# Key norm scale applied to the query side, bias table in one rounded pass, and a new order of loads in a conditioned attention and PEER layer

**Profiler page.** How to read it: one execution, slowest core, us unless ns; L and a number is a source line. 1 busy time by engine, 2 the same in 40 slices (tenths; PEclk the granted TensorE clock), 3 DMA queues, 4 the chain that set the end, 5 groups by cost and what they waited for, 6 DMA issues and landing times.

```text
span 435.7 us, 4135 instructions; the slowest of 8 cores (411.4 to 435.7 us)
## 1 busy us (share of the span) xinstructions
PE 313.1 (72%) x1536; PEld 193.5 (44%) x1536; DVE 232.5 (53%) x543; ACT 93.1 (21%) x199; POOL 76.0 (17%) x106
## 2 busy tenths in 40 slices
PE   0799999999999589999889568532545515345644
PEld 0365544869889589863669226100111101101111
DVE  2185522555786153765553478469533785343553
ACT  3532221723713301532240020011000110000002
POOL 4100001000000000100063303323333213333000
PEclk9999999999999955999975768878786678866756
DMA  6986999666026999689649999999999999999991
GB/s 142 321 287 226 284 324 347 226 200 220 2 68 232 286 335 340 211 291 323 244 153 290 322 339 338 337 345 338 338 323 302 335 330 343 330 338 335 338 365 53
DMA packets 17190, 120.94 MB, mean 278 GB/s; under 512 B 2388, under 2 KB 2772, under 8 KB 3602
## 3 DMA queue, kind: packets, MB, share of 16 engines
q0 software_dynamic: 11600, 83.98, 56.8%
q1 hardware_dynamic: 4832, 36.22, 26.2%
q10 hardware_dynamic: 738, 0.48, 0.6%
HBM read 120.41 MB, written 0.26 MB: 277 GB/s over the span
## 4 chain that ended last, share of the span: by engine, by line
PE 43%; DMA 40%; DVE 10%; issue 2%; ACT 2%; POOL 2%; SPq 1%; DVEq 0%; POOLq 0%
DMA uv_rows<-in_peer_uv,ids 34%; PE ps L953 6%; PE ps L1228 5%; PE ps L940 4%; PE ps L941 4%; PE ps L942 4%; PE ps L962 4%; PE ps L1006 3%; DMA xr<-in_x_in 3%; PE ps L1058 3%; DVE uv_rows L901 3%; DMA a_raw<-in_w_ada 3%; PE ps L985 2%; PE ps L1142 2%; PE ps L1081 2%
## 5 line engine op out<-in xcount | busy, mean ns | idle before, releaser
L1228 PE MATMUL ps<-uv_rows,diag 128*64 128x512 f32 x256 | 88.9, 857 | 91.9 <-DVE diag L913 91.9
L901 DVE CUSTOM_DVE_ANT_0 uv_rows<-uv_rows,ps 128x1024 f32<-128x1024 f32 x64 | 77.4, 1220 | 83.6 <-DMA uv_rows<-in_peer_uv,ids 83.5
L1228 PEld LDWEIGHTS ps<-uv_rows,diag 128*64 128x64 f32 x256 | 23.8, 197 | 154.8 <-DVE diag L913 107.6
L371 POOL DMA_INDIRECT uv_rows<-in_peer_uv,ids x64 | 60.4, 944 | 157.9 <-PE ps L1228 114.0
L632 DVE CUSTOM_DVE_ANT_0 a_raw<-a_raw,silu_row 128x1024 f32<-128x1024 f32 x48 | 56.5, 1219 | 24.0 <-DMA a_raw<-in_w_ada 24.0
L571 ACT ACTIVATE act_sb<-dots 128x4 f32<-128x4 f32 (+2 forms) x19 | 3.9, 205 | 170.9 <-DVE dots L901 170.9
L355 POOL DMA_DIRECT2D a_raw<-in_w_ada x16 | 8.5, 532 | 168.2 <-DVE mod_sum L632 113.2
L953 PE MATMUL ps<-table_sb,relb_rows 33*128 33x512 f32 x32 | 30.2, 1097 | 0.0
L1188 PEld LDWEIGHTS ps<-h,w_pq 128*128 128x128 f32 x192 | 28.2, 239 | 1.6 <-issue 1.6
L1188 PE MATMUL ps<-h,w_pq 128*128 128x64 f32 x192 | 28.4, 323 | 0.0
L940 PE MATMUL ps<-xt_hi,qw_hi 128*128 128x512 f32 (+3 forms) x64 | 21.4, 335 | 0.6 <-DVE qw_lo L700 0.6
(11 more groups left out here) (240 smaller groups left out, 446.5 us busy)
## 6 DMA issues: line engine op xcount, KB each, us to landing
a_raw<-in_w_ada POOLq DMA_DIRECT2D x16, 1024.0 KB, 8.8
a_raw<-in_w_ada SPq DMA_DIRECT2D x8, 1024.0 KB, 7.4
w_pq<-in_w_pq SPq DMA_DIRECT2D x4, 2048.0 KB, 17.7
wo_sb<-in_w_o SPq DMA_DIRECT2D x4, 1024.0 KB, 15.0
xr<-in_x_in SPq DMA_DIRECT2D x4, 512.0 KB, 12.8
wq_diff<-in_w_q SPq DMA_DIRECT2D x2, 1024.0 KB, 12.6
wk_diff<-in_w_k SPq DMA_DIRECT2D x2, 1024.0 KB, 18.2
wq_fox<-in_w_q SPq DMA_DIRECT2D x2, 1024.0 KB, 22.7
```

Of the source, the lines that this page charges most:

```text
L371: pool.indirect_dma_start(uv_rows[:, n % UV_SLOTS, :], None, peer_uv, bass.IndirectOffsetOnAxis(ap=ids[:, n:n + 1], axis=0)).then_inc(uv_l ...
L901: V.tensor_tensor_reduce(uv_rows[:, slot, 0:D], uv_rows[:, slot, 0:D], ps[:, 5:7, :].rearrange("p a n -> p (a n)"), 1.0, 0.0, ALU.mult, AL ...
L1228: done = mm(ps[half * OWN:(half + 1) * OWN, 0, :], diag[:, g % DIAGS, e, :], uv_rows[:, slot, D + half * HALF:D + (half + 1) * HALF], star ...
```

**Old kernel.**

| what | value |
|---|---|
| time, median of 3 runs | 433.69 us (428.5 to 434.26) |
| time of the profiled execution | 437.45 us |
| its span on the slowest core (core 7) | 435.7 us |
| spans of the 8 cores | 411.4 to 435.7 us |
| TensorE busy | 313.1 us (72%) |
| VectorE busy | 232.5 us (53%) |
| ScalarE busy | 93.1 us (21%) |
| DMA | 120.94 MB, mean 278 GB/s |
| chain of waits by engine | TensorE 43%, DMA 40%, VectorE 10% |

**Computes.**

```python
mod = silu(c) @ w_ada + b_ada
sh1, sc1, gt1, sh2, sc2, gt2 = split(mod, 6)
h = rmsnorm(x, g_pre_mix) * (1.0 + sc1) + sh1
qd, kd, vd, qf, kf, vf, fl = split(h @ w_in)
# 4 differential heads, two maps each, T5 relative-position bias
s_d = q_blk @ kd.T * scale + rel_bias[t5_bucket(dist)]
p_diff = softmax(s_d)[map 0] - lam * softmax(s_d)[map 1]
o_d = rmsnorm(p_diff @ vd, g_subln) * (1.0 - lambda_init)
# 8 forgetting heads, bias from the cumulated log_sigmoid(fl + b_f)
s_f = qf_blk @ kf.T * scale + cum_q - cum_k
o_f = softmax(s_f) @ vf
x = x + gt1 * rmsnorm(concat(o_d, o_f) @ w_o, g_post_mix)
h = rmsnorm(x, g_pre_ffn) * (1.0 + sc2) + sh2
# PEER: 8 heads, each takes the 16 best of 128 x 128 experts
q = h @ w_pq
a = gelu(peer_u[ids] . h)
x = x + gt2 * rmsnorm(sum(gate * a * peer_v[ids]), g_post_ffn)
```

**Modification.** The scale of the first norm (`mod[:, 1]`) no longer goes into `xt` but into the high and low copies of `qw`, and into the forget weights. The turned slices of x therefore wait for no w_ada unit, and go through four banks. `qw` is made slice by slice of the width (8 groups with 4 head pairs each in one bank) and no longer pair by pair. The T5 bias is 16 matmuls of a 97-row table in f32r, whose rows 64 to 96 hold the low part of rel_bias; they run after all slices of x, and the result is kept as a high and a low part, added in two f32r matmuls for each pass. The forget weights come with the vector load. The query weights are asked for after six w_ada units, ahead of the last two; the key weights are cut by columns. Later tiles of w_ada are taken by VectorE at other places, and w_v, w_o, w_pq and the PEER keys at other waits.

```diff
@@ loads, SyncE @@
-            for a in range(ADA1):
...
-            for g in range(2):
...
-            sp.wait_ge(qw_mm, 2 * PAIRS)
+            for a in range(ADA1 - 2):
+                load_ada(a)
+            load_q(0)
+            for a in range(ADA1 - 2, ADA1):
+                load_ada(a)
+            load_k(0)
+            load_q(1)
+            load_k(1)
+
+            sp.wait_ge(qw_mm, KD)
             sp.dma_start(wv_diff[:, :, :], w_v[0]).then_inc(wv_loaded[0], 16)
-            sp.wait_ge(q_rows_mm, 2)
             sp.dma_start(wv_fox[:, :, :], w_v[1]).then_inc(wv_loaded[1], 16)
...
+            sp.wait_ge(qw_mm, 2 * KD)
+            load_o(0)
             sp.wait_ge(scores_mm, PASSES)
-            for i in range(1, 4):
-                sp.dma_start(wo_sb[:, 2 * i:2 * i + 2, :], w_o[:, 2 * i:2 * i + 2, :]).then_inc(wo_loaded[i], 16)
+            load_o(2)
+            load_o(3)
+            sp.dma_start(w_pq0[:, :, :, :], w_pq[0]).then_inc(pq_loaded[0], 16)
             sp.wait_ge(g_mm, KD // 2)
-            sp.dma_start(wo_sb[:, 0:2, :], w_o[:, 0:2, :]).then_inc(wo_loaded[0], 16)
-            sp.dma_start(w_pq0[:, :, :, :], w_pq[0]).then_inc(pq_loaded[0], 16)
+            load_o(1)
+            sp.wait_ge(turned, PASSES)
+            sp.dma_start(keys_sb[:, :, :], keys).then_inc(keys_loaded, 16)
@@ ScalarE @@
-            for k in range(KD):
+            def keys_high(k):
+                act.wait_ge(xt_mm, k + 1)
+                act.activation(xt_hi[:, k, :], ps[:, 2 + k % 4, :], ACT.Copy).then_inc(xt_hi_done, 1)
+
+            def first_mods(k):
...
-                act.wait_ge(xt_mm, k + 1)
-                act.activation(xt_hi[:, k, :], ps[:, 2 + k % 2, :], ACT.Copy, scale=mod[:, 1, k:k + 1]).then_inc(xt_hi_done, 1)
...
+            for k in range(4):
+                keys_high(2 * k)
+                keys_high(2 * k + 1)
+                first_mods(k)
+            for k in range(4, KD - 1):
+                first_mods(k)
             act.wait_ge(bias_mm, 1)
-            act.activation(bias[:, :], ps[:, 6, :], ACT.Copy).then_inc(bias_ready, 1)
+            act.activation(bias_hi[:, :], ps[:, 6, :], ACT.Copy).then_inc(bias_hi_done, 1)
+            first_mods(KD - 1)
...
+                for k in range(KD):
+                    act.wait_ge(qw_mm, KD * g + k + 1)
+                    act.activation(qw_hi[:, k, :, :].rearrange("p b c -> p (b c)"), ps[:, qw_bank(k), :], ACT.Copy,
+                                   scale=mod[:, 1, k:k + 1]).then_inc(qw_hi_done, 1)
@@ VectorE @@
-            for k in range(1, KD):
+            for k in range(KD):
                 ada_tiles(2)
-                xt_low(k - 1)
-            xt_low(KD - 1)
+                if k < 4:
+                    xt_low(2 * k)
+                    xt_low(2 * k + 1)
...
+            for k in range(KD):
+                qw_low(0, k)
             forget_abs()
-            qw_low(0)
+            ada_tiles(2)
...
+            ada_tiles(1)
+            spread_sums(2)
             row_max(3)
-            spread_sums(2)
             spread_sums(3)
-            qw_low(1)
+            for k in range(KD):
+                qw_low(1, k)
+                if k % 2 == 1:
+                    ada_tiles(1)
...
-            ada_tiles(6)
+            ada_tiles(9)
             mod_out(2)
+            mod_out(3)
+            mod_out(4)
             for n in range(TT, PASSES):
                 probs_low(n)
-            ada_tiles(8)
-            mod_out(3)
+            ada_tiles(3)
...
-            ada_tiles(3)
-            mod_out(4)
...
-            ada_tiles(8)
+            ada_tiles(5)
             mod_out(5)
@@ TensorE @@
-                if k >= 2:
-                    pe.wait_ge(xt_lo_done, k - 1)
+                if k >= 4:
+                    pe.wait_ge(xt_lo_done, k - 3)
...
             for k in range(KD):
                 keys_turned(k)
-                if k < KD - 1:
-                    for r in range(2 * k + 2, 2 * k + 4):
-                        bias_rows(r)
+            pe.wait_ge(table_ready, 1)
+            pe.wait_ge(relb_rows_ready, 2 * N_DIFF)
+            for r in range(BLK):
+                done = mm(ps[:, 6, :], relb_rows[:, r, :], table_r[:, CORES * r:CORES * r + T], start=(r == 0), stop=(r == BLK - 1))
+            done.then_inc(bias_mm, 1)
...
-                    mm(dst, ident[:, :], bias[:, T - width:], start=True, stop=False, skip_group_check=True)
+                    pe.wait_ge(bias_lo_done, 1)
+                    pe.wait_ge(table_ready, 2)
+                    mm(dst, ident_r[:, :], bias_hi[:, T - width:], start=True, stop=False, skip_group_check=True)
+                    mm(dst, ident_r[:, :], bias_lo[:, T - width:], start=False, stop=False, skip_group_check=True)
```

More of the change, by code:

```diff
@@ L42 @@
 FL_LOW_ROW = 32
+BIAS_LOW_ROW = 64
+BIAS_ROWS = BIAS_LOW_ROW + 33
 A_SLOTS, UV_SLOTS = 3, 11
@@ L86, in bucket_table @@
             table[min(large, N_BUCKETS - 1), m] = 1.0
+    table[BIAS_LOW_ROW:BIAS_LOW_ROW + N_BUCKETS] = table[0:N_BUCKETS]
     return table
@@ L104, in head_rows, with build_layer @@
     return np.repeat(np.eye(FOX_HEADS, dtype=np.float32), BLK, axis=1)
-def build_layer(nc, x_in, xo_in, vecs, lams, b_f, rel_bias, table, mask_in, places_in, heads_in, own_in, w_fl, keys,
+def build_layer(nc, x_in, xo_in, vecs, lams, b_f, rel_bias, table, mask_in, places_in, heads_in, own_in, keys,
                 w_ada, w_q, w_k, w_v, w_o, w_pq, peer_uv, out):
@@ L166, in build_layer @@
             [(0, "product", [P, D], F32), (4 * KB, "diag", [P, DIAGS, max(GROUPS), OWN], F32), (8 * KB, "gate2", [P, HALF], F32),
[L167 removed]
+             (10 * KB, "x1_rows", [P, HALF], F32), (12 * KB + 512, "keys_sb", [P, 2, P], F32)])
         gate1_spread = probs[:, 0:D].rearrange("p (a n) -> p a n", a=2)
[L171 removed]
+        xn_hi, xn_lo, h_own, q_rows, bias_hi, fl, wfl_gained, wfl_hi_lo, bias_lo, ident_r, xr, w_pq1, w_pq2 = region(
             "rows", 32 * KB,
             [(0, "xn_hi", [P, TT, D], F32R), (16 * KB, "xn_lo", [P, TT, D], F32R)],
[L174 to L176 removed]
+            [(0, "h_own", [P, KD, OWN], F32), (2 * KB, "q_rows", [P, HALF], F32), (4 * KB, "bias_hi", [P, T], F32R),
+             (6 * KB, "fl", [FOX_HEADS, 2, T], F32), (10 * KB, "wfl_gained", [P, KD, FOX_HEADS], F32),
+             (10 * KB + 256, "wfl_hi_lo", [P, KD, FL_LOW_ROW + FOX_HEADS], F32R), (12 * KB, "bias_lo", [P, T], F32R),
+             (14 * KB, "ident_r", [P, P], F32R), (16 * KB, "xr", [P, TT, D], F32)],
             [(0, "w_pq1", [P, KD, 4, P], F32), (16 * KB, "w_pq2", [P, KD, 4, P], F32)])
         wfl_hi, wfl_lo = wfl_hi_lo[:, :, 0:FOX_HEADS], wfl_hi_lo[:, :, FL_LOW_ROW:]
[L181 removed]
+        wfl_sb = vec[:, W_FL:].rearrange("p (k h) -> p k h", h=FOX_HEADS)
+        (silu_spread, square, table_sb, relb_rows, rstd_diag_x, lam_row, lam_prod, relb, relb_hl, table_r,
          xt_hi, xt_lo, wq_diff, wk_diff, wq_fox, wk_fox, qw_hi, qw_lo,
[L183 removed]
+         gt_diff, gt_fox, o_raw, o_sq, o_rstd, o_t, wv_diff, wv_fox, pt_fox_hi, pt_fox_lo, pt_diff_hi, pt_diff_lo,
          wo_sb, w_pq0,
@@ L225, in sem @@
             return ctx.enter_context(nc.semaphore(name))
-        vec_loaded, wfl_loaded, keys_loaded, xo_loaded, lam_loaded = (sem(n) for n in ("vec_loaded", "wfl_loaded", "keys_loaded", "xo_loaded", "lam_loaded"))
-        relb_loaded, table_loaded, forget_loaded, mask_loaded, places_loaded = (sem(n) for n in ("relb_loaded", "table_loaded", "forget_loaded", "mask_loaded", "places_loaded"))
+        vec_loaded, keys_loaded, xo_loaded, lam_loaded = (sem(n) for n in ("vec_loaded", "keys_loaded", "xo_loaded", "lam_loaded"))
+        bias_loaded, forget_loaded, places_loaded = (sem(n) for n in ("bias_loaded", "forget_loaded", "places_loaded"))
         x_loaded = [sem(f"x_loaded{i}") for i in range(TT)]
@@ L294, in _, with load_q, load_k, load_o @@
                 sp.dma_start(a_raw[:, a % A_SLOTS, :], w_ada[a]).then_inc(a_loaded[a % A_SLOTS], 16)
-            for g in range(2):
+            def load_q(g):
                 for i in range(2):
                     sp.dma_start(wq_of[g][:, 4 * i:4 * i + 4, :], w_q[g, :, 4 * i:4 * i + 4, :]).then_inc(wq_loaded[g][i], 16)
+            def load_k(g):
                 for i in range(2):
-                    sp.dma_start(wk_of[g][:, 2 * i:2 * i + 2, :], w_k[g, :, 2 * i:2 * i + 2, :]).then_inc(wk_loaded[g][i], 16)
-            sp.wait_ge(qw_mm, 2 * PAIRS)
+                    cols = slice(i * HALF, (i + 1) * HALF)
+                    sp.dma_start(wk_of[g][:, :, cols], w_k[g, :, :, cols]).then_inc(wk_loaded[g][i], 16)
+            for a in range(ADA1 - 2):
[7 more added lines that the diff above has]
+            sp.wait_ge(qw_mm, KD)
             sp.dma_start(wv_diff[:, :, :], w_v[0]).then_inc(wv_loaded[0], 16)
-            sp.wait_ge(q_rows_mm, 2)
             sp.dma_start(wv_fox[:, :, :], w_v[1]).then_inc(wv_loaded[1], 16)
+            def load_o(i):
```

(118 more changed lines are left out.)

55 lines of the change are left out of this document (27 added, 28 removed).

**Estimate beforehand.** TensorE was taken to pace the front end from 20 to 64 us, with loads remaining after the change. 16 us saved, 3 lost and some 3 from a shorter wait: about 16 us, so 417.5 us, range 407 to 429.

**Effect.** The kernel now needs 1.6% more time.

The changed kernel takes 440.41 us (median of 4 runs, 439.94 to 442.61) against 433.64 us (428.5 to 434.26, 4 runs): the ratio is 1.016 with a 95% interval of 1.010 to 1.022. So it is slower by some 1.6%; whether by as much as 2% the interval leaves open. The forecast was 417.5 us.

What follows compares the result with a forecast made beforehand.

Steps and rivals of the forecast that it cites:

- TensorE's f32 bias and the turned slices pace the front end: From 20 to 64 us, 2.00 us of turned slice alternates with 3.71 us of bias passes; TensorE busy 43.2 of 44 us.
- its main term: Front end: bias in one pass, out of the alternation with the scale's wait, so scores start about 16 us earlier.
- the forecast's own two stations: Front end: query rows start at 64.53 us before; eight w_ada units and first query weights land by about 50 us after.
- It charged 3 us: Second group's queries by keys: of some 13 us more VectorE work, 3 us charged to the path for tiles between low parts.
- the 13 us wait for a w_ada load: At 138.30 us, ahead of the second group's probabilities: 13.07 us, counted as unchanged, though the sum credits some 3 us.
- The 11 more tiles ahead of the low parts: VectorE takes 24 later tiles instead of 13 ahead of the second group's probabilities, some 13 us more VectorE work.
- The way to the other side: Nine tiles ahead of low probabilities wait, TensorE idles 12 us more, slow clock follows: 432 us; chance of slower 0.04.
- the wrong helper: At the nine tiles: the w_ada units they wait for share the DMA with w_o and w_pq.
- the gathers only shift: Gathers, late in the kernel: they only move in time; no separate gain or loss was given.

**Why the prediction was wrong.**

Main cause, shown: the changed kernel puts nine w_ada tiles on VectorE ahead of the low parts of the second group's probabilities, and the units of the last four haven't landed. VectorE runs them in the order of the program, so TensorE waits 16.2 us, instead of 5.6 us before, for a low part that needs none of these tiles. It then works at a granted clock of 0.50, as the kernel before also does after its wait. With five tiles there instead of nine and the other four right behind, the wait fell to 0.8 us, the slow stretch behind it went, and the kernel took 420.7 us instead of 440.4 us; that lies in the forecast's range of 407 to 429 us. The new order of tiles put into the kernel before, alone, made it 453.0 us against 438.5 us (fastest 451.1 against 429.9 us).

In the two profiled executions the account closes: a lead of 15.3 us at the first row maximum, 4.3, 5.8 and 10.6 us lost up to the low part, 0.7 us won back to the first gather and 2.3 us behind it, which leaves the changed kernel's span 2.4 us longer.

Point by point:

- The forecast said that TensorE's f32 bias and the turned slices pace the front end of the slowest core, and that the change takes this away. Right: TensorE's busy time from 20 to 64 us fell from 43.2 to 28.3 us.
- It had the scores start 16 us earlier, its main term. Measured were 13.5 us at the first low part of the queries by keys and 15.3 us at the first row maximum; the forecast's own two stations, the query rows at 64.5 us before and the loads landed by about 50 us, lie 14.5 us apart. The loads do land as estimated, though at 292 GB/s from 20 to 64 us and not at 320 to 340: VectorE is done with the last tile of the eighth unit at 51.9 us. But the lead holds only against the four slow cores of before: there, cores 0, 3, 4 and 5 reached that first low part at 57.5 to 63.0 us, and the changed kernel's eight reach it at 62.8 to 67.5 us. The change made the slow cores faster there and the fast ones no faster.
- It charged 3 us for the four tiles between the low parts of the queries by keys. Mis-sized: from the fourth to the fifth row maximum 22.8 us went by instead of 17.0 us, so 5.8 us, and a wait of 5.2 us for a unit came ahead of it. With these four tiles moved behind all eight low parts, and the nine left, the kernel took 436.2 us, 4.2 us less.
- The step that failed: the forecast counted the 13 us wait for a w_ada load ahead of the second group's probabilities as unchanged, and its sum then credited 3 us for a shorter one. The 11 more tiles ahead of the low parts were priced as work of VectorE only. They are also loads that must have landed: VectorE's single wait of 8.8 us became two of 10.0 and 5.5 us, TensorE's 5.6 us became 16.2 us, and a lead of 5.2 us became a lag of 5.4 us.
- The way to the other side that the forecast named, nine tiles that wait, TensorE idle for 12 us more and a slow clock after it, is in the main what happened: TensorE waited 10.6 us more. It was given too little weight (0.04 for slower) and too low a price (432 us, against 440.4 measured, as it came on top of the 4.3 and 5.8 us lost ahead of it), its slow clock was there before the change, and it was named with the wrong helper: putting the loads of w_o and w_pq back where they were left the time at 441.1 us.
- It said that the gathers only shift. Right: from the first gather to the end 213.0 us go by, against 215.3 us before.

The Trainium skill, in "TensorE: Matmul & The Clock Gate", section "HAM oscillation — how this bites in real kernels", describes a kernel in which TensorE falls to half clock during waits for DMA and starts its next work slowly. The traces agree: after the 16.2 us wait the 64 products with the first value weights took 13.5 us, as they did after the 5.6 us wait of the kernel before, and 7.1 us where the wait was gone.

**What to carry to other kernels.**

Where an engine runs its work in program order, as VectorE does here, a prefetched unit that it consumes is a load on the path of everything queued behind it. Before moving such work earlier, count which of its loads will have landed at that place, and put the rest behind the step that another engine waits for. Price a wait of TensorE with the slow stretch after it. Where the cores of one profile differ by 6%, read a front-end gain on each of them and not only on the slowest.

**What the runs showed of the hardware.**

- In the kernel before, cores 1, 2, 6 and 7 ran the 32 passes of the f32 bias at a median of 1057 ns and the other four at 589 ns. TensorE was busy nearly all the time on both kinds (43.2 of 44 us on core 7 from 20 to 64 us, 22.9 of 24 us on core 3 from 20 to 44 us). The granted clock from 20 to 64 us reads 0.50 for core 1 and 1.00 for cores 2, 6 and 7, with the same durations, so the durations show the slow rate also where the record shows none. Core 1's window:

```profile
20.00:64.00 44.00, 44.00 (x101) 23.45 (x101) 23.52 (x41) 13.11 (x33) 0.00 (x0) 0.50 0.93 300
```

The Trainium skill, in "TensorE: Matmul & The Clock Gate", section "Seeing it yourself", warns that these clock events have been seen to be unreliable on trn2; these rows agree.

- The half clock also held for 40 us while TensorE was busy: in one execution with five tiles and none between the queries by keys, one core was granted 0.52 from 120 to 138 us and 0.50 from 138 to 160 us with TensorE busy for 39.8 of 40 us, while another core of the same run was granted 1.00. Core 1 got through 88 matmul passes from 120 to 138 us, core 2 through 153. From 90 to 120 us TensorE had been busy on core 1 for 27.8 of 30 us, with an idle stretch of 1.72 us just before 120 us, and core 2 for 29.5 of 30 us. What sets it off for one core and not for another no run here shows.
